# Hymba decoder block on eight cores: SSM weight preparation an operation a half slot, GLU's first steps in halves, W_o gains a chunk a slot, norm vectors on two semaphores

**Trace summary.** One profiled execution on the slowest core, in us unless ns is written; L12 is line 12 of the kernel. 1 busy time (PEld: TensorE's weight loads), 2 busy tenths in 40 slices (PEclk: granted clock), 3 DMA queues, 4 the chain that ended last, 5 costly groups with the idle time before them and its releaser, 6 DMA issues.

```text
span 2611.6 us, 41082 instructions; the slowest of 8 cores (2593.9 to 2611.6 us)
## 1 busy us (share of the span) xinstructions
PE 2450.4 (94%) x12992; PEld 1201.4 (46%) x12992; DVE 1533.9 (59%) x2445; ACT 809.7 (31%) x1630; POOL 438.5 (17%) x630
## 2 busy tenths in 40 slices
PE   4988889877999999999999999999999999999998
PEld 2435668633444434444444444444444444444443
DVE  5566887464888777777777120017887877710003
ACT  5634433464666432222222000003222222200002
POOL 0125666531322000000000000000000000000002
PEclk9988889988999999999999999999999999999999
DMA  9617776454998777555555855537888756564447
GB/s 264 140 64 125 121 115 121 118 138 125 196 209 202 205 136 139 86 90 84 89 89 85 186 109 107 111 81 149 173 170 178 156 82 90 90 120 74 80 73 265
DMA packets 235007, 341.75 MB, mean 131 GB/s; under 512 B 163760, under 2 KB 172336, under 8 KB 213168
## 3 DMA queue, kind: packets, MB, share of 16 engines
q0 software_dynamic: 32400, 173.09, 40.9%
q1 hardware_dynamic: 202400, 166.05, 23.6%
HBM read 406.13 MB, written 63.96 MB: 180 GB/s over the span
## 4 chain that ended last, share of the span: by engine, by line
PE 75%; DVE 8%; issue 5%; DMA 5%; ACT 4%; SPq 1%; POOL 1%; DVEq 0%; POOLq 0%; ACTq 0%
PE ps L658 39%; PE ps L684 23%; PE ps L453 3%; PE ps L442 2%; PE ps L623 2%; PE ps L464 2%; DMA xt.30_72<-x 2%; PE ps L557 1%; DVE ast.24_66 L1051 1%; DVE hn.151_193 L1110 1%; DMA hnT.152_194<-hn.151_193 1%; DVE ast.25_67 L1051 1%; ACT hn.151_193 L1585 1%; SPq L1999 1%; DVE Ab.148_190 L1091 1%
## 5 line engine op out<-in xcount | busy, mean ns | idle before, releaser
L1218 DVE TENSOR_TENSOR hf.243_285<-ps,gpo.198_240 128x512 f32<-128x512 f32 x16 | 11.1, 692 | 249.9 <-ACT junk.153_195 L1633 236.6
L658 PE MATMUL ps<-hnT.152_194,wsm.160_202 128*128 128x512 bf16 x528 | 121.1, 379 | 0.0
L658 PE MATMUL ps<-hnT.152_194,wsm.161_203 128*128 128x512 bf16 x528 | 121.1, 379 | 0.0
L658 PE MATMUL ps<-hnT.152_194,wsm.162_204 128*128 128x512 bf16 x528 | 121.1, 379 | 0.0
L658 PE MATMUL ps<-hnT.152_194,wsm.159_201 128*128 128x512 bf16 x528 | 121.1, 379 | 0.0
L1633 ACT ACTIVATE ps<-ps 128x512 f32<-128x512 f32 x32 | 18.6, 582 | 293.5 <-DVE ev.184_226 L1211 142.3
L1155 DVE TENSOR_TENSOR wsm.162_204<-raw.158_200 128x1024 bf16<-128x1024 bf16 x110 | 74.9, 684 | 47.6 <-PE ps L684 47.6
L1633 ACT ACTIVATE junk.153_195<-ps 128x512 bf16<-128x512 f32 x16 | 9.6, 597 | 255.7 <-PE ps L684 255.7
L658 PEld LDWEIGHTS ps<-hnT.152_194,wsm.159_201 128*128 128x128 bf16 x528 | 51.8, 98 | 62.7 <-issue 0.8
L658 PEld LDWEIGHTS ps<-hnT.152_194,wsm.161_203 128*128 128x128 bf16 x528 | 51.7, 98 | 62.3
L658 PEld LDWEIGHTS ps<-hnT.152_194,wsm.160_202 128*128 128x128 bf16 x528 | 51.7, 98 | 62.3
(11 more groups left out here) (1453 smaller groups left out, 6171.1 us busy)
## 6 DMA issues: line engine op xcount, KB each, us to landing
raw.155_197<-w_gate POOLq DMA_DIRECT2D x22, 1024.0 KB, 10.3
raw.156_198<-w_up POOLq DMA_DIRECT2D x22, 1024.0 KB, 10.3
raw.158_200<-w_gate POOLq DMA_DIRECT2D x22, 1024.0 KB, 10.8
raw.157_199<-w_up POOLq DMA_DIRECT2D x22, 1024.0 KB, 10.6
woscr<-w_o POOLq DMA_DIRECT2D x16, 512.0 KB, 7.1
xr.146_188<-x SPq DMA_DIRECT2D x8, 1024.0 KB, 6.5
xr.147_189<-x SPq DMA_DIRECT2D x8, 1024.0 KB, 6.4
hscr<-xr.146_188 SPq DMA_DIRECT2D x8, 1024.0 KB, 5.2
```

Source lines behind the costliest of these rows:

```text
L658: mi = mm(ps[:, (2 + p) % 8, :], lhsT=lhs[:, c, :], rhs=rhs[:, c, :], start=(c == 0), stop=(c == 7))
```

**Timings so far.**

| | us |
|---|---|
| time before, median of 3 (2611.50 to 2614.52) | 2611.91 |
| the profiled execution, its own time | 2613.16 |
| its span, core 7, the slowest (cores: 2593.9 to 2611.6) | 2611.6 |
| PE busy | 2450.4 (94%) |
| DVE busy | 1533.9 (59%) |
| ACT busy | 809.7 (31%) |
| POOL busy | 438.5 (17%) |

**Computes.**

```python
xn   = rms_norm(x, g_pre_mix)                       # x (8, 2048, 2048) float32
q, k, v, u = split(xn @ w_in)                       # 1024, 256, 256, 1024 columns
attn = sliding_window_attention(rotary(q), rotary(k), v, sinks)   # window 128, 16 heads of 64
# S5 SSM, 64 groups of 16 channels, 64 complex states each
s_t  = lam * s_(t-1) + Bbar @ u_t                   # complex, over 2048 steps
y    = Re(C @ s) + d_skip * u
z    = gelu(y)
ssm  = z * sigmoid(z @ w_glu + b_glu)               # w_glu 1024 x 1024
mix  = concat[rms_norm(attn, g_attn_out), rms_norm(ssm, g_ssm_out)] @ w_o
h    = x + rms_norm(mix, g_post_mix)
f    = rms_norm(h, g_pre_ffn)
out  = h + rms_norm((silu(f @ w_gate) * (f @ w_up)) @ w_down, g_post_ffn)   # 5632 wide
```

**Modification.** The six POOL operations of `prep_c` for a block are issued one in each of six half slots, from half slot 8(b-2) on, where they were issued three in each of the two half slots of S = 4(b-3)+5. The first three GLU steps run the matmuls on `wglu[0]` of all three steps first, and then those on `wglu[1]`, whose load now counts on `d_glc`. `wo_gain` takes one chunk a slot in n = 15 to 30, where it took two a slot in n = 20 to 27. The load of `gpf` is issued one place later and counts on `d_gbc`, and `out_gain` waits for `gpm` alone.

```diff
-            def glu(n):
+            def glu(n, cs=range(8)):
                 tb, e8 = divmod(n, 8)
-                if n == 0:
+                if n == 0 and cs[0] == 0:
                     te.wait_ge(a_zg, 16)
                     te.wait_ge(a_pe, 128)
-                    te.wait_ge(d_glu, 32)
+                    te.wait_ge(d_glu, 16)
+                if n == 0 and cs[-1] == 7:
+                    te.wait_ge(d_glc, 80)
                 if n >= 3:
                     te.wait_ge(a_th, n - 2)
-                for c in range(8):
+                for c in cs:
...
-                m.then_inc(p_gl, 1)
+                if cs[-1] == 7:
+                    m.then_inc(p_gl, 1)
...
-                    glu(n)
+                    if n == 0:
+                        for m in range(3):
+                            glu(m, range(4))
+                    glu(n, range(4 if n < 3 else 0, 8))
...
                 if S == 0:
-                    ve.wait_ge(d_gp, 32)
+                    ve.wait_ge(d_gp, 16)
...
             def h_norm(tt):
                 ve.wait_ge(a_hr, 5 * tt + 5)
+                if tt == 0:
+                    ve.wait_ge(d_gbc, 32)
...
-                for c in (2 * n - 40, 2 * n - 39):
-                    if 0 <= c < 16:
-                        wo_gain(c)
+                if 0 <= n - 15 < 16:
+                    wo_gain(n - 15)
...
-            def prep_c(b, part):
+            def prep_c(b, op):
                 q0 = 4 * b
-                n0 = 6 * (b - 3)
+                n0 = 6 * (b - 3) + op
+                part = op // 3
...
-                n0 += 3 * part
-                if part == 0:
+                if n0 == 0:
                     ge.wait_ge(v_prep, 36)
-                    ge.wait_ge(p_so, 4 * (b - 2))
-                if n0 > 0:
+                if op % 3 == 0:
+                    if n0 > 0:
+                        ge.wait_ge(g_prep, n0)
+                    ge.tensor_tensor(out=o(c, 9), in0=bc(Cf, part, 9), in1=lk(0, 8, 9), op=ALU.mult).then_inc(g_prep, 1)
+                elif op % 3 == 1:
+                    ge.tensor_tensor(out=o(d, 9), in0=bc(Cf, 1 - part, 9), in1=lk(1, 8, 9), op=ALU.mult).then_inc(g_prep, 1)
+                else:
                     ge.wait_ge(g_prep, n0)
-                ge.tensor_tensor(out=o(c, 9), in0=bc(Cf, part, 9), in1=lk(0, 8, 9), op=ALU.mult).then_inc(g_prep, 1)
-                ge.tensor_tensor(out=o(d, 9), in0=bc(Cf, 1 - part, 9), in1=lk(1, 8, 9), op=ALU.mult).then_inc(g_prep, 1)
-                ge.wait_ge(g_prep, n0 + 2)
-                ge.tensor_tensor(out=oC(part), in0=o(c, 9), in1=o(d, 9),
-                                 op=ALU.add if part == 0 else ALU.subtract).then_inc(g_prep, 1)
+                    if op == 2:
+                        ge.wait_ge(p_so, 4 * (b - 2))
+                    ge.tensor_tensor(out=oC(part), in0=o(c, 9), in1=o(d, 9),
+                                     op=ALU.add if part == 0 else ALU.subtract).then_inc(g_prep, 1)
...
                     for b in range(3, 8):
-                        if S == PREP_C[b][0]:
-                            prep_c(b, half % 2)
+                        if 0 <= half - 8 * (b - 2) < 6:
+                            prep_c(b, half - 8 * (b - 2))
...
-            ge.dma_start(out=wglu[1][:, :, :], in_=glscr).then_inc(d_glu, 16)
+            ge.dma_start(out=wglu[1][:, :, :], in_=glscr).then_inc(d_glc, 16)
...
                     dma(out=gpm[:, :], in_=gvecs[1:2, :].partition_broadcast(128)).then_inc(d_gp, 16)
-                    dma(out=gpf[:, :], in_=gvecs[2:3, :].partition_broadcast(128)).then_inc(d_gp, 16)
                     load_res(0)
+                    dma(out=gpf[:, :], in_=gvecs[2:3, :].partition_broadcast(128)).then_inc(d_gbc, 16)
                     load_res(1)
```

**Outcome.** Run time went down by 0.7%.

The changed kernel took 2593.81 us (median of 4 runs, 2592.34 to 2594.40) beside 2611.70 us of the kernel before: 17.9 us less, a ratio of 0.993 with a 95% interval of 0.9913 to 0.9947. The profiled execution took 2592.34 us, its slowest core 2590.8 us.

The account below looks back on a forecast made before the run. PE, busy for 94% of the span, was taken to bound the kernel, with four stages passing their ends on. Terms of 7, 3, 2 and 3 us took 15 us off 2611.9, giving 2597 us, between 2586 and 2607.

Parts of the forecast that it names:

- The C side of the SSM weights: SSM stage: one POOL operation a half slot shortens the phase table's wait; 1.5 us a block, five blocks, 7 us in all.
- the feared other way: Late SSM stage: spread operations delay busy POOL's rotary products and tables, a microsecond a half slot; 2618 us, chance of slower 0.05.
- idle and slow clock together: SSM stage: PE's idling behind POOL's block and the slower matmuls after it could together return 5 us a block.
- The scaling of W_o: GLU stage, paced by DVE: one gain a slot relieves eight slots and burdens eight others; 2 us.
- The halves of the first GLU steps: GLU's start: twelve matmuls on the first half fill some of the 7.0 us weight wait; about 3 us.
- The first norm vector on a semaphore of its own: Output projection: DVE no longer waits for the unused second vector, so the first lands some 3 us sooner.

**Why the prediction was right in its time, and wrong in one term of its sum.**

The forecast was 2597 us, with 2586 to 2607 as the range, and 2593.81 us was measured: 17.9 us less than before, where 15 were forecast. The main cause is the SSM stage, where POOL's six C-side operations for a block of weights no longer run in one go: the stage fell from 345.2 to 336.7 us in the mean over the cores, and with these operations alone put back it took 344.2 us while every later stage kept its length.

**The C side of the SSM weights was forecast at 7 us, and is worth 7.5 to 8.5.** The wait was read rightly: with the block in one go, the phase table that ACT, DVE and PE live on waits for some 10 us behind it, and PE's waits for DVE's scan, which needs that table, fell from 10.1 to 4.9 us in the mean over the cores. But the forecast took five equal blocks at 1.5 us each, and they were not equal. The first eight slots took 69.6 us before and 65.1 after, the next four 33.3 and 31.3, the four after them 32.2 and 31.3. In block 6, where POOL also has rotary products, the four slots took 34.5 us before and 36.5 after, a loss; in block 7 they took 42.1 and 39.2. So the feared other way, late POOL work in the late slots, did happen in one block and took 2 us, not enough to eat the rest. That the blocks add up to nearly the forecast 7 us is in part luck. PE's new waits of 7.8 and 5.1 us for POOL in blocks 6 and 7 look like more. With these blocks' operations packed so that they end earlier, both waits vanished, and the stage was 336.4 us, the same.

**This gain lies in PE's busy time, at a higher clock, and not in its idle time.** The prediction put idle and slow clock together and did not say which would give. PE's idle time in the stage was 30.4 us before, 30.1 after and 29.9 with the block put back: what the early blocks gave back, the new waits for POOL took. Its busy time, for the same matmuls, was 314.9, 306.6 and 314.3 us. Both kernels' clock records have two levels, full and half speed, and a group of 16 matmuls takes 3.45 us at full speed and 5.64 to 5.91 us behind a gap, part of it at the lower level. Time at the lower level in the SSM stage fell from 48.6 to 33.3 us. The Trainium skill, page "TensorE: Matmul & The Clock Gate", section "Terms", reckons the penalty as that time multiplied by one less the ratio of the clocks; an estimate by that page is 15.3 times a half, 7.6 us. The traces agree, with 8.3 us less of busy time in the mean over the cores.

**The scaling of W_o was forecast at 2 us and is worth 5.4: this is the step that failed.** The prediction said that pairs relieve eight slots and burden eight others, as if DVE's sum in a slot counted. With the pairs put back, the GLU stage took 114.2 us, beside 108.8. The order in DVE's list counts as well. With pairs only in slots that have no score maximum, and no more chunks in a period of two slots than in the changed kernel, the stage still took 113.6 us. What PE awaits from DVE then stands behind two chunks. The maxima, on which the exponential and the next scores depend, started 1.6 us after their scores in the mean, beside 1.2 with one chunk ahead (in one case 2.2 beside 0.25), and PE waited 8.6 us in place of 5.3 for DVE's statistics of the gated output. How much each of the two costs, no run separates. Burdening the other eight slots costs little: two of the intervals between maxima grew, by 0.6 and 0.4 us.

**The halves of the first GLU steps were forecast at 3 us and are worth 2.1.** Without them the GLU stage took 110.9 us. Twelve matmuls do run in the wait for the second half of the weights, and PE's wait for that transfer fell from 7.0 to 1.5 us in the mean over the cores. But the gain is near the 1.9 us by which the first scores come sooner, 11.5 us after the last projection piece in place of 13.4. After that PE waits for the softmax.

**The first norm vector on a semaphore of its own was forecast at 3 us and is worth 2.7 to 3.3.** The output projection's stretch fell from 303.8 to 300.5 us, and was 303.2 with both vectors together again. In the mean over the cores DVE starts 5.6 us after the issue in place of 8.0. The prediction took "some 3 us sooner", and it is 2.4.

Put back one at a time, the four parts cost 7.5, 2.1, 5.4 and 2.7 us, 17.7 in all, against 17.9 us measured for the whole. They add up because each acts in a stage, or a part of one, that follows the others, and the feed-forward part takes 1687 to 1689 us in every kernel. The stretches come from one profile of each kernel. In one such profile the untouched SSM stage took 342.0 us, with two cores at 0.8125 of the full clock for about 150 us; the other five kernels with the operations spread or packed had 336.4 to 338.1 us there, and the two with them in one go 344.2 and 345.2.

**What to carry to other kernels.**

Work off the critical path that is put into an engine's list costs by what stands behind it, not by its sum alone: find the operations that the chain awaits (here a score maximum, a statistic or a phase table) and keep what is directly ahead of them short. A new wait in the list of waits is not yet a cost; compare the length of the whole stage, slot by slot, before moving anything for it. When the matmul count is the same and the busy time falls, look at the time at the lower clock. Take busy and idle time as means over all cores: on core 0 alone more than half of the SSM gain looked like idle time, and in the mean over the eight almost none of it was.

**What the runs showed of the hardware.**

A 128x576 float32 product of two tensors on POOL took 1206 ns at least and 1758 ns at most in ten executions of the same line on core 0 of the changed kernel (1216 ns the median); what made the long ones long is not shown. The Trainium skill, page "GPSIMD Engine Reference", section "Elementwise — side-by-side cycle accounting", gives about 2.6 cycles an element for such an operation at 1.2 GHz; an estimate from it is 1.25 us, and the median agrees.

PE's clock records in the profiles of both kernels have two levels only, 1.0 and 0.5 of full speed, as the section "What's actually happening" of "TensorE: Matmul & The Clock Gate" in the Trainium skill says of its 2.4 and 1.2 GHz. With both norm vectors together, two cores of the profile also had 0.8125 for about 150 us. Unexpected was how much of the SSM stage was at the half level, 48.6 of 345.2 us in the kernel before, though PE was busy for nine tenths of it.
